# Four products of a zero weight behind each score of the attention sweep

## What was changed

The plan gets a new item, `zeros`. It stands directly behind each of the four scores of a slot; in the first two places of a step it is left out where the step is the first of its sequence, since `OB` has no open group there. Each item is four products with 64 columns of a constant whose values are zero there (`neglast` is zero but for its last row and column), against 256 columns of a constant, accumulated into the two halves of `OB`. Nothing waits for them, and they wait for nothing.

```diff
+    def zeros(kk, open_group):
+        if step(kk) and open_group:
+            plan.items.append(("zeros", kk))
...
         score(4 * kk + 9)
+        zeros(kk, step(kk) and STEPS[kk][2] > 0)
...
         score(4 * kk + 10)
+        zeros(kk, step(kk) and STEPS[kk][2] > 0)
...
         score(4 * kk + 11)
+        zeros(kk, True)
...
         score(4 * kk + 12)
+        zeros(kk, True)
...
+                elif kind == "zeros":
+                    for part in range(2):
+                        for hh in range(2):
+                            e0.matmul(OB[hh * 64:hh * 64 + 64, :], lhsT=neglast[:, 0:64], rhs=CSF[:, 0:256],
+                                      start=False, stop=False)
```

## What the kernel has to compute

```python
def stick_breaking_attention(q, k, v):
    ...
        z = jnp.einsum('bqhd,bkhd->bhqk', qb, kb,
                       preferred_element_type=jnp.float32) * scale
        ...
        log_fail = jnp.where(mask, jax.nn.log_sigmoid(-z), 0.0)
        after = lax.cumsum(log_fail, axis=3, reverse=True) - log_fail
        log_a = jax.nn.log_sigmoid(z) + after
        a = jnp.where(mask, jnp.exp(log_a), 0.0)
        outs.append(jnp.einsum('bhqk,bkhd->bqhd', a.astype(v.dtype), vb))
...
        mix = jnp.concatenate([y_pool, y_sb], axis=-1) @ w_out[i]
        h = h + rms_norm(mix, g_mix_post[i])
        m = rms_norm(h, g_mlp_pre[i]) @ w_up[i]
        m = jnp.square(jax.nn.relu(m)) @ w_down[i]
        h = h + rms_norm(m, g_mlp_post[i])
        gate = jax.nn.sigmoid(h @ w_ple_gate[i])
        e = rms_norm(p[i] @ w_ple_proj[i], g_ple[i])
        h = h + gate * e
```

## The kernel as it stood

| | |
|---|---|
| median of 3 executions | 1956.68 us |
| the profiled execution, its own time | 1955.54 us |
| its span, on core 1 | 1954.0 us |
| TensorE busy with matmuls | 1634.7 us (84%) |
| VectorE busy | 1189.9 us (61%) |
| ScalarE busy | 1009.6 us (52%) |
| mean granted TensorE clock, core 1 | 0.914 |
| the same, median of each die | 0.915 and 0.916 |
| TensorE on the chain that ended last | 65% |

### One profiled run, no edit

The page is one execution under the profiler, slowest core; times in us unless marked ns, Lnnn a source line. Parts: engine busy times, 40 slices in busy tenths (PEclk is TensorE's granted clock), DMA queues, the critical chain, the costliest instruction groups (busy, mean ns, idle before and its releaser), DMA issues.

```text
span 1954.0 us, 40480 instructions; the slowest of 8 cores (1926.6 to 1954.0 us)
## 1 busy us (share of the span) xinstructions
PE 1634.7 (84%) x14344; PEld 871.5 (45%) x14344; DVE 1189.9 (61%) x1949; ACT 1009.6 (52%) x1447; POOL 318.0 (16%) x524
## 2 busy tenths in 40 slices
PE   3887888889888888888858888719999999999996
PEld 1443333334333333333323333307666666666663
DVE  1267777678788888898858766703434443443343
ACT  2466666676777776766657666502323333333332
POOL 1112111122132223222111111110010101000100
PEclk9899998798899988998869877759999999999999
DMA  9853222245143325231144442272222222222211
GB/s 222 198 132 70 68 57 52 74 78 79 57 72 63 85 33 81 40 57 29 30 85 69 121 113 57 73 197 56 73 74 69 92 73 74 73 94 67 74 67 44
DMA packets 94371, 157.34 MB, mean 81 GB/s; under 512 B 22464, under 2 KB 63968, under 8 KB 92128
## 3 DMA queue, kind: packets, MB, share of 16 engines
q1 hardware_dynamic: 72624, 109.71, 18.1%
q0 software_dynamic: 21552, 45.03, 15.3%
HBM read 187.13 MB, written 29.39 MB: 111 GB/s over the span
## 4 chain that ended last, share of the span: by engine, by line
PE 65%; ACT 11%; issue 9%; DVE 7%; SPq 3%; DMA 3%; POOL 2%; ACTq 0%; DVEq 0%; POOLq 0%
PE BG L1205 9%; PE Z L1219 9%; PE Z L1126 8%; PE PX L1178 8%; PE BG L974 5%; ACT FT L1380 5%; PE BG L987 4%; PE PX L1243 3%; PE Z L1119 3%; PE PX L944 3%; DVE XT L1598 2%; PE PX L1137 2%; PE BG L1049 2%; ACT FT L1414 2%; PE PX L1143 1%
## 5 line engine op out<-in xcount | busy, mean ns | idle before, releaser
L1380 ACT ACTIVATE FT<-Z 128x1024 f16<-128x1024 f32 x576 | 574.9, 1034 | 212.7 <-PE PX L1178 193.4
L1126 PE MATMUL Z<-MS,BIG 64*128 64x256 bf16 x2304 | 244.2, 292 | 74.1 <-ACT FT L1380 71.4
L1178 PE MATMUL PX<-FT,BIG 128*64 128x256 f16 x2304 | 242.0, 311 | 34.3 <-ACT FT L1387 17.2
L1205 PEld LDWEIGHTS BG<-MS,BIG 128*128 128x128 bf16 x4096 | 242.0, 98 | 31.7 <-issue 1.9
L1205 PE MATMUL BG<-MS,BIG 128*128 128x128 bf16 x4096 | 252.1, 220 | 1.7 <-DVE MS L1623 1.7
L1435 ACT ACTIVATE MS<-BG 128x512 f32<-128x512 f32 x128 | 76.6, 598 | 335.2 <-PE BG L1205 335.2
L851 POOL COPY MS<-MS 128x4 f16<-128x4 f16 x112 | 104.3, 931 | 664.9 <-DVE MS L1562 664.8
L1562 DVE TENSOR_TENSOR_SCAN MS<-PX,MS 128x520 f16<-128x520 f16 x144 | 177.9, 1235 | 30.4 <-PE PX L1137 29.8
L1178 PEld LDWEIGHTS PX<-FT,BIG 128*64 128x64 f16 x2304 | 119.6, 119 | 163.2 <-issue 143.9
L1635 DVE TENSOR_TENSOR FT<-MS 128x512 bf16<-128x512 f32 x64 | 44.3, 693 | 217.5 <-ACT MS L1435 217.5
L1126 PEld LDWEIGHTS Z<-MS,BIG 64*128 64x128 bf16 x2304 | 72.2, 96 | 216.0 <-issue 204.8
(11 more groups left out here) (149 smaller groups left out, 2254.3 us busy)
## 6 DMA issues: line engine op xcount, KB each, us to landing
BIG<-xkp SPq DMA_DIRECT2D x64, 512.0 KB, 4.3
FT<-g_post SPq DMA_DIRECT2D x48, 512.0 KB, 3.9
XT<-xtp POOLq DMA_DIRECT2D x20, 512.0 KB, 7.4
wuscr<-w_up POOLq DMA_DIRECT2D x32, 256.0 KB, 4.8
wdscr<-w_down POOLq DMA_DIRECT2D x32, 256.0 KB, 4.0
BIG<-wuscr SPq DMA_DIRECT2D x2, 4096.0 KB, 17.2
BIG<-wdscr SPq DMA_DIRECT2D x2, 4096.0 KB, 18.0
BIG<-w_in SPq DMA_DIRECT2D x24, 256.0 KB, 11.6
```

Of the source, the lines that this page charges most:

```text
L1126: inst = e0.matmul(z[:, hh * 512 + par * 256:hh * 512 + (par + 1) * 256], lhsT=KTP[pr][lo:hi, at:at + 128], rhs=QT2[s % 2][lo:hi, pr, :], ...
L1178: inst = e0.matmul(OB[lo:hi, :], lhsT=FVP[pr][:, at + lo:at + hi], rhs=F[k % 3][:, slot, hh * 256:(hh + 1) * 256], start=(t == 0 and part ...
L1205: inst = e0.matmul(BG[r % 2][:, i * 128:(i + 1) * 128], lhsT=WUP[:, kc, (4 * q + i) * 128:(4 * q + i + 1) * 128], rhs=hnT[b % 2][:, kc, :] ...
L1380: e0.activation(out=F[k % 3][:, 1 + 2 * a:3 + 2 * a, :].rearrange("p j (h t) -> p j h t", h=2), in_=Z[n % 2][:, :].rearrange("p (h j t) -> ...
```

## Forecast, written ahead of the run

The prediction took TensorE, at a granted clock of only 0.91, as nearest to the limit in the attention sweep, up to about 1270 us. It summed 156 us added, 70 absorbed and 70 given back to 1973 us, range 1915 to 2030 us.

## On the chip

The kernel now needs 3.2% more time.

| | before | after |
|---|---|---|
| median | 1958.45 us (1954.97 to 1962.37, 4 runs) | 2020.69 us (2013.11 to 2027.85, 4 runs) |
| TensorE busy | 1634.7 us (84%) | 1750.8 us (87%) |
| granted clock, median of die 0 / die 1 | 0.915 / 0.916 | 0.953 / 0.954 |
| TensorE on the chain that ended last | 65% | 70% |

The ratio is 1.0317, 95% interval [1.028, 1.0354]: slower, by 62 us. The prediction was 1973 us.

The account below looks back on a forecast made before the run.

Parts of the forecast that it names:

- The price of an item: Attention sweep, TensorE: each of 512 items costs 0.28 to 0.33 us at full clock, 143 to 169 us together, 156 counted.
- I expect 70 us of the added work to fall into waits: Attention sweep: items behind one score and ahead of the next, which often waits for ScalarE, have 70 us absorbed.
- 70 us back from the clock: Attention sweep: added products fill gaps and raise TensorE's granted clock, giving back 70 us, of 126 us at most.
- The strongest way to the other side: Clock almost full through the whole sweep gives back 120 us, 85 us are absorbed: 49 us faster, 1908 us.
- The rival: Sweep: items stand between a score and work ScalarE and VectorE wait for; halved, at least 50 us stay; no chance given.

## Looking back

### Why the prediction was wrong in size

The main cause of the outcome: the 512 items (four products of a zero weight each) cost TensorE 156 to 173 us in a sweep where it is the engine nearest to the limit, and only 97 to 113 us came back, 49 to 66 from a higher clock and 47 from idle time that they filled. The remaining 60 us are the measured loss (62 us, 1958 to 2021 us).

The prediction summed three terms, 156 added, 70 absorbed in waits and 70 given back by the clock, to 16 us slower. The direction was right, at a stated chance of 0.52 only, and each term had the right sign. The time lies inside the wide range of 1915 to 2030 us, but the loss was four times as large. The miss is 44 us: 23 us are idle time that was not filled, and 21 us are price and clock together, which the traces split less surely (17 and 4 us by the upper ends).

- **The price of an item** was put at 0.28 to 0.33 us, 143 to 169 us in all, and taken from the middle. From its start to the next product's it measured 0.335 us, 171 us in all; the account gives 156 to 173 us, so up to 17 us of the miss. The lower bound came from eight products in a row, where the 0.1 us that a change of layout costs is shared by four pairs; an item of two pairs mostly pays it in full. The kernels with one, two and four pairs per item give 110, 173 and 283 us by the same account, so a pair is about 0.11 us and the fixed part 0.1 us.
- **"I expect 70 us of the added work to fall into waits"** is the step that failed most: 47 us did, 23 us of the miss. The reason given was that the items stand ahead of scores that wait for ScalarE, 71 us in all. These waits only shrank from 71.4 to 58.4 us. Most of what TensorE waits for is itself work that began with one of its own products a moment before, so a delayed product delays the end of the wait too: ScalarE's idle time ahead of its sigmoids grew from 212.7 to 243.1 us. This last reading is by the traces; no run isolates it. One other place was tried and did not help: with the same items behind the fills, directly ahead of products that wait, the idle time was the same to 1 us and the ratio 1.0305 against 1.0317.
- **70 us back from the clock** was near: time at half clock (granted clock 0.5) in the sweep fell from 248 to 116 us, worth 49 to 66 us. That the clock is what gives it back was tested with the same products over 32 of the array's 128 rows. They hold TensorE as long (0.34 us an item), and the granted clock stayed at 0.90 between 150 and 1150 us instead of rising to 0.97. On the three cores with the highest clocks the sweep took 57 us more than with the change, and over all cores the kernel took 98 us more.
- **The strongest way to the other side**, the clock giving back 120 us and waits 85 us, asked for nearly all 248 us at half clock and 85 of the 194 us idle. Even twice the products left 89 us at half clock and filled only 73 us of the idle time, and that kernel was 6.4% slower.

The Trainium skill's "TensorE: Matmul & The Clock Gate", in "What's actually happening", says that "the default state is throttled, and activity releases the throttle". By the change the trace agrees, 0.915 to 0.953 over the span; by the products over 32 rows it holds only for some activity, as these kept the engine just as busy (893 of 1000 us, against 880 with the change) and the clock stayed at 0.90.

The rival, that the loss came from where the items stand rather than from how long they take, fell: moved, they cost the same, and halved or doubled in length they cost 50 and 126 us instead of 62. The halved kernel alone would not have told them apart (50 us were also the rival's forecast); its clock had risen less, with at most 30 us given back against 66.

Still open: why items so rarely fell into waits, and whether a short stretch exists in which the clock returns more than the items cost. Of the sweep's eight groups of equal sequences none did: the nearest was the first, 51.7 to 52.8 us. Single stretches of four steps came out up to 2.7 us shorter, in one profile of each kernel.

### What to carry to other kernels

Before adding products whose results are not needed, to keep TensorE's clock up, read the time at half clock in that stage: at most half of it can come back (124 us here, of which 49 to 66 did), while the products cost 156 to 173 us here. Price such an item with its fixed part, from its start to the next product's start between two unlike products, not from the spacing inside a run of like ones. And don't count idle time as free room: of 194 us idle, the added work took up 47, in either of the two places tried.

### What was not expected of the hardware

- Products whose weights are all zero raised the granted clock: 0.915 to 0.953 over the span, and 0.77 to 0.97 between 1150 and 1200 us on the slowest cores. (The constant has a single value that is not zero, outside the 64 columns used.) Weights of other values were not tried.
- Products over 32 rows, with the same columns and the same time on TensorE, did not raise it: 0.90 from 150 to 1150 us on core 0, as before, and over the span 0.872 to 0.910 in three runs, where before had 0.908 to 0.925.
- A product of another layout behind the zeros costs about 0.1 us more: 0.34 us ahead of a projection, 0.24 us ahead of a value product of the same layout. With the products over 32 rows it was 0.33 us ahead of value products too.
- Groups of products took on average 1.72 times as long at half clock as at full clock, not twice: four scores 0.54 us against 0.32.
- The clock's return is not proportional to the work: one pair per item took 59 us from the time at half clock, two pairs 131, four pairs 158.
